# Gate-up weights of a mixture-of-experts block fetched in whole rows of 8 KB instead of pieces of 2 KB

**Profile.** How to read it: one execution, slowest core, us unless ns; L and a number is a source line. 1 busy time by engine, 2 the same in 40 slices (tenths; PEclk the granted TensorE clock), 3 DMA queues, 4 the chain that set the end, 5 groups by cost and what they waited for, 6 DMA issues and landing times.

```text
span 2250.4 us, 37586 instructions
## 1 busy us (share of the span) xinstructions
PE 2108.3 (94%) x11367; PEld 1606.5 (71%) x11368; DVE 1521.1 (68%) x1908; ACT 1468.0 (65%) x1944; POOL 323.4 (14%) x327
## 2 busy tenths in 40 slices
PE   5999999999988499999999999999999999999997
PEld 4777777777766377878777777777776777676683
DVE  4355455553545678888888777787786688675585
ACT  4456565653332378888788687787785687675583
POOL 1000000001123211202011121111111121010022
PEclk9899999958989599999999999999999999999996
DMA  6300000110113789999899898899897899797694
GB/s 193 60 24 19 19 20 19 50 73 29 58 39 116 266 268 381 370 381 372 292 342 334 289 342 291 298 377 296 290 376 244 282 338 318 279 313 242 221 318 176
DMA packets 250409, 507.19 MB, mean 225 GB/s; under 512 B 44454, under 2 KB 62676, under 8 KB 250228
## 3 DMA queue, kind: packets, MB, share of 16 engines
q1 hardware_dynamic: 234724, 462.98, 58.4%
q0 software_dynamic: 15632, 43.53, 7.5%
HBM read 470.25 MB, written 38.54 MB: 226 GB/s over the span
## 4 chain that ended last, share of the span: by engine, by line
PE 71%; DVE 12%; issue 9%; ACT 4%; DMA 2%; POOL 1%; SPq 0%; DVEq 0%; ACTq 0%; POOLq 0%
PE bank L1001 23%; PE bank L1023 12%; PE bank L773 8%; PE bank L1035 6%; DVE w_low L1799 6%; PE bank L871 4%; PE bank L1052 3%; PE bank L826 2%; PE bank L853 2%; PE bank L801 2%; PE bank L816 2%; PE bank L842 2%; PE bank L1117 1%; PE bank L991 1%; DVE act_low L1813 1%
## 5 line engine op out<-in xcount | busy, mean ns | idle before, releaser
L1799 DVE TENSOR_TENSOR w_low<-gu_w,w_high 128x1024 fp32r<-128x1024 f32 x528 | 620.0, 1223 | 242.2 <-ACT w_high L1357 234.0
L1357 ACT CAST w_high<-gu_w 128x1024 fp32r<-128x1024 f32 x528 | 534.9, 1050 | 163.4 <-PE bank L1001 86.7
L1001 PE MATMUL bank<-w_high,x_high 128*128 128x512 f32 x1056 | 416.1, 394 | 3.0 <-DVE w_low L1799 3.0
L1001 PE MATMUL bank<-w_high,x_low 128*128 128x512 f32 x1056 | 413.9, 392 | 0.0
L1001 PE MATMUL bank<-w_low,x_high 128*128 128x512 f32 x1056 | 413.3, 391 | 0.0
L1799 DVE TENSOR_TENSOR w_low<-dn_w,w_high 128x1024 fp32r<-128x1024 f32 x264 | 315.1, 1225 | 19.5 <-ACT w_high L1357 13.2
L1357 ACT CAST w_high<-dn_w 128x1024 fp32r<-128x1024 f32 x264 | 270.8, 1050 | 23.1 <-PE bank L1001 13.4
L1023 PE MATMUL bank<-w_high,act_high 128*128 128x512 f32 x528 | 212.6, 403 | 23.9 <-DVE act_low L1813 23.9
L1001 PEld LDWEIGHTS bank<-w_high,x_high 128*128 128x128 f32 x1056 | 199.0, 188 | 46.6 <-DVE w_low L1799 3.8
L1001 PEld LDWEIGHTS bank<-w_high,x_low 128*128 128x128 f32 x1056 | 198.8, 188 | 42.8
L1001 PEld LDWEIGHTS bank<-w_low,x_high 128*128 128x128 f32 x1056 | 199.1, 189 | 42.1
(11 more groups left out here) (223 smaller groups left out, 3136.7 us busy)
## 6 DMA issues: line engine op xcount, KB each, us to landing
gu_w<-in_w_gate_up SPq DMA_DIRECT2D x528, 512.0 KB, 11.3
dn_w<-in_w_down SPq DMA_DIRECT2D x132, 1024.0 KB, 18.4
w_st<-in_w_in SPq DMA_DIRECT2D x14, 512.0 KB, 4.8
xt<-in_x SPq DMA_DIRECT2D x8, 512.0 KB, 4.4
wo_sb<-in_w_out SPq DMA_DIRECT2D x2, 2048.0 KB, 9.7
x<-in_x SPq DMA_DIRECT2D x8, 512.0 KB, 4.2
residual_rows<-x SPq DMA_DIRECT2D x8, 512.0 KB, 2.7
h_rows<-h SPq DMA_DIRECT2D x8, 512.0 KB, 2.9
```

Source lines behind the costliest of these rows:

```text
L1001: mm = pe.matmul(bank[:, 2 * h + g, :], a[:, k, :], b, start=False, stop=last)
L1357: act.copy(w_high[:, u % RING, :], src).then_inc(high_ready, 1)
L1799: dve.tensor_tensor(w_low[:, u % RING, :], raw, w_high[:, u % RING, :], ALU.subtract).then_inc(split_ready, 1)
```

**Timings so far.**

| | before |
|---|---|
| time, median of 3 runs | 2253.32 us (2247.72 to 2255.8) |
| profiled execution, its time | 2252.55 us |
| profiled execution, its span | 2250.4 us |
| TensorE matmul busy | 2108.3 us (94%) |
| VectorE busy | 1521.1 us (68%) |
| ScalarE busy | 1468.0 us (65%) |
| moved by DMA | 507.19 MB, mean 225 GB/s |
| gate-up fetches | 528 of 512 KB, median 11.3 us from issue to landing |
| down fetches | 132 of 1024 KB, median 18.4 us from issue to landing |

**Task.**

```python
def expert_block(args):                        # xb: the tokens of one block, e: its expert
    xb, e = args
    gu = xb @ w_gate_up[e] + b_gate_up[e]      # [1024, 2048]: 1024 gate columns, then 1024 up columns
    gate = jnp.minimum(gu[:, :D_FF], SWIGLU_LIMIT)
    up = jnp.clip(gu[:, D_FF:], -SWIGLU_LIMIT, SWIGLU_LIMIT)
    act = (up + 1.0) * (gate * jax.nn.sigmoid(SWIGLU_ALPHA * gate))
    return act @ w_down[e] + b_down[e]         # [1024, 1024]
...
out = jnp.einsum('tkd,tk->td', y_assign.reshape(T, TOP_K, D), gates)
```

**Patch.** The raw gate-up weights lie in the buffer by rows of the weight, first gate and up, then the half. Each of eight transfers of 1 MB brings whole rows (8 KB each to one partition) where sixteen of 512 KB brought pieces of 2 KB. A row is fetched again when its unit of the second half has been split and both sets of extra products are done; before, the pieces of the first half waited only for units of the first half and for the first set. ScalarE and VectorE read two runs of 512 elements, and so do the extra products.

```diff
-        gu_w = at("gu_w", [P, 2, KT, 2, HALF], F32, R)
+        gu_w = at("gu_w", [P, KT, 2, 2, HALF], F32, R)
...
-            def load_gu(e, s):
-                h, k = s // 4, 2 * (s % 4)
-                for g in range(2):
-                    c0 = FF * g + HALF * h
-                    sp.dma_start(gu_w[:, h, k:k + 2, g, :], w_gate_up[e, P * k:P * k + 2 * P, c0:c0 + HALF]
-                                 .rearrange("(k p) f -> p k f", p=P)).then_inc(d_gu[s], 16)
+            def load_gu(e, k):
+                sp.dma_start(gu_w[:, k].rearrange("p g h f -> p (g h f)"), w_gate_up[e, P * k:P * k + P, :]).then_inc(d_gu[k], 16)
...
                 sp.wait_ge(over_half, i)
+                sp.wait_ge(over_psum, i)
                 sp.sem_inc(sp_passed, 1)
                 for s in range(KT):
-                    if s == 4:
-                        sp.wait_ge(over_psum, i)
-                        sp.sem_inc(sp_passed, 1)
-                    sp.wait_ge(split_ready, UNITS * i + (2 * s + 2 - UNITS))
+                    sp.wait_ge(split_ready, UNITS * i + (KT + s + 1 - UNITS))
                     load_gu(e, s)
...
-                        rhs = bias[:, h] if k < 0 else gu_w[:, h, k]
+                        rhs = bias[:, h] if k < 0 else gu_w[:, k, :, h, :]
...
-                        act.wait_ge(d_gu[u // 2], 32 * i + 32)
-                        src = gu_w[:, u // KT, u % KT, :, :].rearrange("p g f -> p (g f)")
+                        act.wait_ge(d_gu[u % KT], 16 * i + 16)
+                        src = gu_w[:, u % KT, :, u // KT, :]
...
-                    act.copy(w_high[:, u % RING, :], src).then_inc(high_ready, 1)
+                    act.copy(w_high[:, u % RING, :].rearrange("p (g f) -> p g f", g=2), src).then_inc(high_ready, 1)
...
-                        raw = (gu_w[:, u // KT, u % KT, :, :].rearrange("p g f -> p (g f)") if u < 2 * KT
-                               else dn_w[:, u - 2 * KT, :])
+                        raw = gu_w[:, u % KT, :, u // KT, :] if u < 2 * KT else dn_w[:, u - 2 * KT, :].rearrange("p (g f) -> p g f", g=2)
+                        high, low = (w[:, u % RING, :].rearrange("p (g f) -> p g f", g=2) for w in (w_high, w_low))
...
-                        dve.tensor_tensor(w_low[:, u % RING, :], raw, w_high[:, u % RING, :], ALU.subtract
+                        dve.tensor_tensor(low, raw, high, ALU.subtract
```

More of the change, by code:

```diff
@@ L1350, in high_part @@
                     if u < 2 * KT:
-                        act.wait_ge(d_gu[u // 2], 32 * i + 32)
-                        src = gu_w[:, u // KT, u % KT, :, :].rearrange("p g f -> p (g f)")
+                        act.wait_ge(d_gu[u % KT], 16 * i + 16)
+                        src = gu_w[:, u % KT, :, u // KT, :]
                     else:
                         act.wait_ge(d_dn[u // 2 - KT], 16 * i + 16)
-                        src = dn_w[:, u - 2 * KT, :]
+                        src = dn_w[:, u - 2 * KT, :].rearrange("p (g f) -> p g f", g=2)
                     act.wait_ge(unit_used, UNITS * i + slot_free(u))
-                    act.copy(w_high[:, u % RING, :], src).then_inc(high_ready, 1)
+                    act.copy(w_high[:, u % RING, :].rearrange("p (g f) -> p g f", g=2), src).then_inc(high_ready, 1)
             slot_gate = slot_in[:].bitcast(F32)
```

**Effect.** Slower: a run takes 1.2% more time than it did.

The kernel became slower: 2278.93 us (2275.78 to 2280.73) against 2251.72 us in the same series, ratio 1.0119 with a 95% interval of 1.0096 to 1.0143. The profiled execution took 2280.73 us, its span is 2278.6 us.

What follows compares the result with a forecast made beforehand. TensorE was taken to set the pace, with ScalarE held back by ring slots TensorE frees. To 2253 us it added about 9 us of stalls in some ten items, giving 2262 us, range 2247 to 2290.

Steps and rivals of the forecast that it cites:

- Wider rows shorten nothing on the path: Gate-up fetches: casts, subtractions and products keep their sizes; fewer, longer transfers only spare the queue some work.
- The release moves, to about the end of the second set of extra products: Gate-up rows in items over 128 tokens: all eight wait for those products, ending near 1239; then 8 MB must arrive.
- The last of the eight rows lands with a margin of about zero, so ten items stall 0 to 2 us on it: Gate-up weights: last row lands near 1262 to 1264, needed at 1264; about 9 us of stalls in all.
- The estimate of 380 GB/s: Gate-up fetch after the late release: assumed rate with full queues, at which the 8.39 MB take 22 us.
- If the transfers hold 420 GB/s, no item stalls and the time stays at 2253: Strongest case for not slower: with 8 KB rows the last lands at 1261; chance of within 0.5% was 0.50.
- Items without extra rows keep about ten microseconds of slack: Gate-up fetches in items without extra rows: rows release earlier, leaving about ten microseconds of slack.

**Why the direction was right, the size too small and the mechanism another.**

The change made the kernel 27 us slower, 2278.93 against 2251.72 us. The forecast was 2262 us within 2247 to 2290, with 0.45 for slower and 0.50 for no difference. The range held the time by luck: the wait that it was drawn around did not occur, and the one that did was not in the sum.

- **Wider rows shorten nothing on the path.** Held. With the slot words (the list of an item's token numbers and gates) issued ahead of the down weights the kernel with whole rows took 2249.60 us, ratio 0.9999 to before: no stall, and no gain either.
- **The release moves, to about the end of the second set of extra products (those of the extra rows behind the sixteenth unit).** Held. In an item with extra rows (more than 128 tokens) the first half of the gate-up weights goes out 32.0 us after its start, together with the second, in place of 16.0. With the wait for those products taken away (the extra rows multiplied with a constant tile) the time was 2252.28 us; with the late release alone put into the kernel before it was 2297.46 us. The loss hangs on the release; whole rows without that wait cost nothing that the time shows.
- **The last of the eight rows lands with a margin of about zero, so ten items stall 0 to 2 us on it.** This is the step that failed: it put a stall of about 9 us in all on these weights, and TensorE did not wait for them once in the loop after its first item. The estimate of 380 GB/s over the whole fetch was close, though of the rates it was taken from the one of 420 is that of down weights: in the item followed, the last row was there 22.4 us after the first issue, 375 GB/s with the start counted in and 423 to 428 once under way. ScalarE waited 2.9 us for gate-up weights in the whole loop, and the units that it is ahead of TensorE covered that. The margin was indeed small: with each row fetched in 2 KB pieces, at 387 to 389 GB/s, ScalarE waited 79.5 us, TensorE 42.1 us, and the time was 2323.28 us.
- **If the transfers hold 420 GB/s, no item stalls and the time stays at 2253.** The rate came true, and TensorE waited for no weights, but the time rose all the same. The forecast followed only the gate-up weights into their casts; what stands behind them in the same queue it put at nothing, without a reason, and there the 27 us were.
- **Items without extra rows keep about ten microseconds of slack.** The weights fetched during them do: all seven of ScalarE's waits for weights fall in items that follow one with extra rows. But the eight items that lost time, 31.0 us together, are items without extra rows that follow one with them.

The main cause: the first half of the next item's gate-up weights starts 16 us later, the down weights go out at the same time as before and so land later, and the slot words of the item after that wait behind both in the one queue of SyncE. In seven of the eight items the list is ready 21 to 22 us after the start, in place of 17 (in the eighth 18.3), and the gather of the next tokens starts that much later. It also takes longer, 8.9 to 11.4 us in place of 7.2 to 7.7. TensorE reaches the transposes of those tokens 29 us into the item and finds them missing: 23.4 us of waits where there was none before. An item with extra rows reaches them 38 us or more after its start, so it is the item without them that waits. Issuing the eight small transfers of slot words ahead of the down weights, and so a stage earlier, took the time back to 2249.60 us, though the gathers still took 8.0 to 12.0 us. With the late release and the old pieces of 2 KB the gathers took 7.3 to 8.1 us and the lists were later still, 22 to 25 us, and the time was 2297.46 us. So the late list is enough for a loss; how much of the 27 us the longer gather adds to it was not isolated.

The Trainium skill, DMA: Bandwidth & Descriptors, section "Queues, rings and completion order", says that SyncE's transfers share one row of rings, and that each DMA engine consumes the descriptors of a ring in their order. The trace agrees: the last of the down weights landed at 1327.51, and the eight transfers of slot words issued behind them, the last at 1316.74, landed from 1327.46 to 1328.90; the list was copied at 1329.15, 21.0 us into the item. Issued ahead of the down weights, they let it be copied 7.5 us into it.

Idle time is only half of the loss. In the eight items TensorE was idle for 14.9 us more (23.1 us for 8.2, for another wait right behind the transposes fell away) and busy for 16.1 us more with the same products. Their mean granted clock was 0.92 to 0.96, against 1.00 in the same items before. In the item followed TensorE idled for 2.15 us at a granted clock of 1.00, which then fell to 0.50, that is from 2.4 to 1.2 GHz, and was still there in the second idle of 1.15 us. Products started 0.43 us apart in place of 0.23, and the eight transposes took 1.67 us in place of 1.04; the item lost 5.3 us, 2.6 of them idle. The Trainium skill, TensorE: Matmul & The Clock Gate, section "Part 1: The HAM clock gate", names an idle state at 1.2 GHz and a busy one at 2.4 GHz, set by how busy the engine has been; the stretches at 0.50 and 1.00 agree with it, and values between are read here as stretches in which the level changed.

**What to carry to other kernels.**

When a change delays a bulk transfer, follow everything that is issued behind it on the same queue, down to the smallest transfer, and ask of each who needs it first; here 8 MB came in time, and a list of token numbers behind them did not. Count what a wait costs in clock as well as in idle time; here that doubled it. Send small transfers that start a chain (list, gather, transpose) ahead of bulk ones that have slack. One buffer read by two passes should be laid out so that the first pass's part can be released alone; if it must be whole, it is the last reader, here an extra pass that only 14 of 33 items have, that sets the release.

**What the hardware showed beyond what was expected.**

Transfers of 512 KB to 64 partitions, in rows of 8 KB, moved 221 to 229 GB/s with the DMA share at 1.01 to 1.04; transfers of 1 MB to 128 partitions in the same rows moved 423 to 428 at a share of 1.01, and the kernel took 2768.48 us for 2278.93. The Trainium skill, DMA: Bandwidth & Descriptors, section "Rules for kernel authors", advises one transfer over 128 partitions in place of two over halves, since these serialize; here sixteen such halves to an item in place of eight whole transfers cost 490 us.

Rows of 8 KB in transfers of 1 MB came about 10% faster than pieces of 2 KB in transfers of 512 KB where gate-up weights alone were moving (423 to 428 against 387 to 389 GB/s), which bought no time while TensorE set the pace. Where the queue was late, whole rows in half as many transfers took 18 us less than the pieces in their old order (2278.93 against 2297.46 us), and 44 us less than pieces in the order of rows (2323.28 us).
